# Keep the running sum of a 31 tap depthwise convolution in a PSUM bank, and let four taps read their product's bank

**Trace summary.** The page is one execution under the profiler, slowest core; times in us unless marked ns, Lnnn a source line. Parts: engine busy times, 40 slices in busy tenths (PEclk is TensorE's granted clock), DMA queues, the critical chain, the costliest instruction groups (busy, mean ns, idle before and its releaser), DMA issues.

```text
span 4189.6 us, 40054 instructions
## 1 busy us (share of the span) xinstructions
PE 3663.3 (87%) x15604; PEld 2828.9 (68%) x15604; DVE 2116.6 (51%) x2801; ACT 1456.5 (35%) x1815; POOL 292.9 (7%) x152
## 2 busy tenths in 40 slices
PE   7999778898999886557998899997898888798998
PEld 5886666586887565444776578884686666586886
DVE  7556799644333345543333343334537677534443
ACT  2223226423222444434221232223435455323222
POOL 3000000000000343200221100000000000000000
PEclk9999899899999988767899899999999999898999
DMA  7553112122222111001111122221121111122222
GB/s 286 186 186 105 65 59 82 61 86 76 96 96 86 61 55 41 26 25 31 33 46 43 65 81 96 96 95 63 61 91 55 51 51 51 46 96 71 96 97 74
DMA packets 94110, 331.52 MB, mean 79 GB/s; under 512 B 10448, under 2 KB 11600, under 8 KB 93664
## 3 DMA queue, kind: packets, MB, share of 16 engines
q1 hardware_dynamic: 92336, 325.68, 23.1%
q10 hardware_dynamic: 1584, 3.28, 0.2%
HBM read 326.82 MB, written 2.10 MB: 79 GB/s over the span
## 4 chain that ended last, share of the span: by engine, by line
PE 66%; DVE 22%; ACT 8%; issue 2%; DMA 0%; POOL 0%; SPq 0%; DVEq 0%; ACTq 0%; POOLq 0%
PE bank L371 16%; PE bank L372 16%; PE bank L373 16%; DVE work L1885 7%; PE bank L416 3%; DVE weight_ring_low L1691 2%; PE bank L440 2%; PE bank L442 2%; PE bank L441 2%; PE bank L375 2%; PE bank L780 2%; DVE scratch L1789 2%; DVE work L2473 1%; ACT weight_ring_high L1042 1%; DVE work L1789 1%
## 5 line engine op out<-in xcount | busy, mean ns | idle before, releaser
L371 PE MATMUL bank<-work_split,weight_ring_high 128*128 128x512 f32 x3664 | 1503.8, 410 | 114.7 <-DVE weight_ring_low L1691 93.2
L372 PE MATMUL bank<-work_split,weight_ring_high 128*128 128x512 f32 x3664 | 1451.5, 396 | 0.0
L373 PE MATMUL bank<-work_split,weight_ring_low 128*128 128x512 f32 x3664 | 1448.5, 395 | 0.0
L371 PEld LDWEIGHTS bank<-work_split,weight_ring_high 128*128 128x128 f32 x3664 | 704.6, 192 | 331.8 <-issue 100.3
L1691 DVE TENSOR_TENSOR weight_ring_low<-weight_ring,weight_ring_high 128x1024 fp32r<-128x1024 f32 (+1 forms) x452 | 547.5, 1211 | 558.2 <-ACT weight_ring_high L1042 545.2
L372 PEld LDWEIGHTS bank<-work_split,weight_ring_high 128*128 128x128 f32 x3664 | 704.9, 192 | 154.7 <-issue 16.0
L373 PEld LDWEIGHTS bank<-work_split,weight_ring_low 128*128 128x128 f32 x3664 | 702.8, 192 | 151.7
L1042 ACT ACTIVATE weight_ring_high<-weight_ring 128x1024 fp32r<-128x1024 f32 (+1 forms) x528 | 554.7, 1051 | 678.3 <-PE bank L373 474.7
L1691 POOL TENSOR_TENSOR weight_ring_low<-weight_ring,weight_ring_high 128x1024 fp32r<-128x1024 f32 x76 | 189.0, 2487 | 968.6 <-ACT weight_ring_high L1042 584.2
L440 PE MATMUL bank<-work_split,weight_ring_high 128*128 128x512 f32 x448 | 180.9, 404 | 64.9 <-DVE work_split L1778 45.0
L1885 DVE SCALAR_TENSOR_TENSOR work<-work,vector_columns 128x511 f32<-128x511 f32 (+7 forms) x264 | 194.7, 737 | 9.3
(11 more groups left out here) (333 smaller groups left out, 3337.5 us busy)
## 6 DMA issues: line engine op xcount, KB each, us to landing
weight_ring<-weights SPq DMA_DIRECT2D x504, 512.0 KB, 3.2
work<-ada_w_T SPq DMA_DIRECT2D x72, 512.0 KB, 4.2
weight_ring<-weights SPq DMA_DIRECT2D x24, 384.0 KB, 3.0
weight_ring<-weights SPq DMA_DIRECT2D x24, 256.0 KB, 2.6
work<-x SPq DMA_DIRECT2D x4, 512.0 KB, 11.5
work<-rel_rows ACTq DMA_DIRECT2D x8, 256.0 KB, 2.7
out<-work SPq DMA_DIRECT2D x1, 2048.0 KB, 6.2
constant_columns<-constants SPq DMA_DIRECT2D x1, 1408.0 KB, 8.2
```

What stands on the lines that cost most here:

```text
L371: e.matmul(bank, pair(w[0], at), x, start=first, stop=False)
L372: e.matmul(bank, pair(w[0], at), x_low, start=False, stop=False)
L373: last = e.matmul(bank, pair(w[1], at), x, start=False, stop=end)
```

**Old kernel.**

| what | value |
|---|---|
| median time | 4193.23 us |
| time of the profiled execution | 4191.44 us |
| its span | 4189.6 us |
| TensorE matmul busy | 3663.3 us (87%) |
| VectorE busy | 2116.6 us (51%) |
| ScalarE busy | 1456.5 us (35%) |
| taps L1885, two SBUF operands in `work`, 264 in all | 194.7 us, 737 ns each |
| same operation reading a bank (L1862), 56 in all | 42.1 us, 751 ns each |
| chain that ended last | PE 66%, DVE 22% (DVE L1885 alone 7%), ACT 8% |

**Task.**

```python
def causal_depthwise_conv(x, w, b):            # y[t] = b + sum_j w[k-1-j] * x[t-j], channel by channel
    ...
def first_block(...):
    ...
        proj = u @ w_in
        xr, gr, conf_in, gate_a, gate_b = jnp.split(proj, IN_SPLITS, axis=-1)

        xr = causal_depthwise_conv(xr, rnn_conv_w, rnn_conv_b)          # 4 taps
        hr = rg_lru(xr, rglru_w_r, rglru_b_r, rglru_w_i, rglru_b_i, rglru_lambda)
        ya = (hr * jax.nn.gelu(gr)) @ rnn_w_proj

        glu = conf_in[..., :D_CONV] * jax.nn.sigmoid(conf_in[..., D_CONV:])
        hb = causal_depthwise_conv(glu, conf_dw_w, conf_dw_b)           # CONF_KERNEL = 31 taps
        hb = jax.nn.silu(layer_norm(hb, conf_ln_g, conf_ln_b))
        yb = hb @ conf_w_proj
        merged = jax.nn.sigmoid(gate_a) * ya + jax.nn.sigmoid(gate_b) * yb
        out = merged @ mix_w_out
```

**Change tried.** The bank that held `("glu_gate", 2)` is given to the convolution. All but the last tap of each of the eight tiles read the running sum from that bank and write it there; the last tap writes the result to its SBUF tile, and a copy of 30 columns brings over the ones that this tap doesn't touch. The recurrence's small products rotate over the other three banks. The recurrence's four taps read the product `xr` from its PSUM bank, which VectorE frees after the last of them, and ScalarE's eight copies of it to scratch go.

```diff
--- before.py
+++ after.py
@@ -283,7 +283,8 @@
         if counting:
             self.plan, self.columns, self.split_units, self.split_at = [], 0, [], {}
         self.ada_at = []
-        self.turns, self.occupant = dict.fromkeys(RINGS, 0), [None] * 8
+        self.rings = dict(RINGS, rg=())
+        self.turns, self.occupant = dict.fromkeys(self.rings, 0), [None] * 8
         self.next_high, self.next_low, self.ada_turn = 0, {"VE": 0, "GP": 0}, 0
 
     def t(self, i, n=None):
@@ -325,7 +326,7 @@
 
     def pe_take(self, e, ring, *key):
 
-        i = RINGS[ring][self.turns[ring] % len(RINGS[ring])]
+        i = self.rings[ring][self.turns[ring] % len(self.rings[ring])]
         self.turns[ring] += 1
         if self.occupant[i] is not None and not self.PE.counting:
             e.wait_ge(*self.freed[self.occupant[i]])
@@ -498,6 +499,9 @@
         U, ready = (lambda k: (r(16 + k), r(8 + k))), (lambda k: self.low_ready(k, "mix1", "u"))
         drain(self.pe_first_products(e, "mix1", [((key, k), "w_in", f0 + k) for k in range(4)
                                                  for key, f0 in (("glu_gate", 24), ("glu", 16))], U, ready))
+        self.conv_bank = self.occupant.index(("glu_gate", 2))
+        self.occupant[self.conv_bank] = ("conv",)
+        self.rings["rg"] = [i for i in range(4, 8) if i != self.conv_bank]
         for k in range(4, KD):
             drain(self.pe_product(e, "lin", ("glu_gate", k), "w_in", 24 + k, U, ready))
             drain(self.pe_product(e, "lin", ("glu", k), "w_in", 16 + k, U, ready))
@@ -538,9 +542,9 @@
             u = self.pe_unit(("rglru", k), [("rglru_w_r", k, 0), ("rglru_w_i", k, 0)])
             w = self.pe_weights(e, u)
             e.wait_ge(*self.VE.at("xc", k))
-            e.matmul(self.pe_take(e, "mat", "rg_r", k), pair(w, 0), self.t(40 + k), start=True, stop=True).then_inc(
+            e.matmul(self.pe_take(e, "rg", "rg_r", k), pair(w, 0), self.t(40 + k), start=True, stop=True).then_inc(
                 PE.sem, PE.mark("rg_r", k))
-            e.matmul(self.pe_take(e, "mat", "rg_i", k), pair(w, 1), self.t(40 + k), start=True, stop=True).then_inc(
+            e.matmul(self.pe_take(e, "rg", "rg_i", k), pair(w, 1), self.t(40 + k), start=True, stop=True).then_inc(
                 PE.sem, PE.mark("rg_i", k))
             self.unit_free[u] = PE.sem, PE.count
             yield
@@ -1184,10 +1188,6 @@
                 self.act_highs(e, "glu", k)
         for k in range(KD):
             self.act_highs(e, "xr", k)
-            e.wait_ge(*PE.at("xr", k))
-            e.wait_ge(*(VE.at("xc", k - 2) if k >= 2 else VE.at("glu", KD - 1)))
-            AC.after(e).activation(S[k % 2], self.bank("xr", k), ACT.Copy).then_inc(
-                AC.sem, AC.mark("xr", k, frees=("xr", k)))
         scan = self.act_recurrence(e)
 
         def gates():
@@ -1873,7 +1873,7 @@
                 VE.sem, VE.mark(*((st, "res", f) if last else ()), frees=key))
         return add
 
-    def dve_taps(self, e, out, x, w, b, n_taps, *name, free=None):
+    def dve_taps(self, e, out, x, w, b, n_taps, *name, frees=None):
 
         VE = self.VE
         if b is None:
@@ -1882,9 +1882,27 @@
             VE.after(e).tensor_scalar(out, x, w(n_taps - 1), b, ALU.mult, ALU.add).then_inc(VE.sem, VE.mark())
         for back in range(1, n_taps):
             yield
+            last = back == n_taps - 1
             VE.after(e).scalar_tensor_tensor(out[:, back:T], x[:, 0:T - back], w(n_taps - 1 - back), out[:, back:T],
                                              ALU.mult, ALU.add).then_inc(
-                VE.sem, VE.mark(*(name if back == n_taps - 1 else ())))
+                VE.sem, VE.mark(*(name if last else ()), frees=frees if last else None))
+        yield
+
+    def dve_taps_in_bank(self, e, k, x, out):
+
+        AC, VE, bank, n = self.AC, self.VE, self.banks[self.conv_bank], CONF_TAPS
+        w = lambda back: self.v("conf_dw_w", (n - 1 - back) * 8 + k)
+        if k == 0:
+            e.wait_ge(*AC.at("glu_gate", 2))
+        VE.after(e).tensor_scalar(bank, x, w(0), self.v("conf_dw_b", k), ALU.mult, ALU.add).then_inc(VE.sem, VE.mark())
+        for back in range(1, n - 1):
+            yield
+            VE.after(e).scalar_tensor_tensor(bank[:, back:T], x[:, 0:T - back], w(back), bank[:, back:T], ALU.mult,
+                                             ALU.add).then_inc(VE.sem, VE.mark())
+        yield
+        VE.after(e).tensor_copy(out[:, 0:n - 1], bank[:, 0:n - 1]).then_inc(VE.sem, VE.mark())
+        VE.after(e).scalar_tensor_tensor(out[:, n - 1:T], x[:, 0:T - n + 1], w(n - 1), bank[:, n - 1:T], ALU.mult,
+                                         ALU.add).then_inc(VE.sem, VE.mark("hb", k, frees=("conv",)))
         yield
 
     def dve_block1(self, e):
@@ -1936,8 +1954,7 @@
         GLU, HB, XC, GR, GA, GB = (lambda k, o=o: t(o + k) for o in (24, 32, 40, 48, 56, 64))
         def conf_conv():
             for k in range(KD):
-                yield from self.dve_taps(e, HB(k), GLU(k), lambda j, k=k: self.v("conf_dw_w", j * 8 + k),
-                                         self.v("conf_dw_b", k), CONF_TAPS, "hb", k)
+                yield from self.dve_taps_in_bank(e, k, GLU(k), HB(k))
         conv = conf_conv()
         for k in range(KD):
             if k >= 4:
@@ -1954,9 +1971,9 @@
             self.lows(e, VE, "xr", k)
             for _ in range(4):
                 next(conv)
-            e.wait_ge(*AC.at("xr", k))
-            drain(self.dve_taps(e, XC(k), S[k % 2], lambda j, k=k: self.v("rnn_conv_w", j * 8 + k),
-                                self.v("rnn_conv_b", k), 4, "xc", k))
+            e.wait_ge(*PE.at("xr", k))
+            drain(self.dve_taps(e, XC(k), self.bank("xr", k), lambda j, k=k: self.v("rnn_conv_w", j * 8 + k),
+                                self.v("rnn_conv_b", k), 4, "xc", k, frees=("xr", k)))
         scan = self.dve_recurrence(e)
 
         def between():
```

**After the run.** Run time stayed within half a per cent, up by 0.19%.

The changed kernel takes 4201.51 us, the median of 20 runs (4198.39 to 4206.95), against 4193.62 us for the kernel before, also 20 runs (4188.71 to 4198.95). The ratio is 1.0019 with a 95% interval of 1.0013 to 1.0025, so the kernel lost between 5 and 10 us.

What follows compares the result with a forecast made beforehand. The prediction took VectorE to set the pace where the change acts. Its terms, 3.3 + 1.6 - 11.6 - 0.7 = -7.4 us, gave about 4185.8 us, predicted as 4186 us with a range of 4172 to 4202 us.

Steps and rivals of the forecast that it cites:

- VectorE paces the stage, and what it pays arrives whole: From 475 to 560 us VectorE is busy 79.80 of 85 us; its savings or costs reach the end nearly whole.
- Writing the sum to a bank saves 30 to 60 ns a tap, -11.6 us: 232 VectorE taps write a bank, estimated 30 to 60 ns shorter each: 232 x 0.05 = -11.6 us.
- Reading the running sum from a bank saves 3 ns a tap, -0.7 us: VectorE taps with the bank as the sum's source, 747 against 750 ns: 232 x 0.003 = -0.7 us.
- The starting copies cost 205 ns more each, +3.3 us: 16 scaled copies starting sums go from 546 to 751 ns with a bank: up to +3.3 us.
- The narrow copies, +1.6 us: Eight added narrow copies of about 0.2 us each on VectorE cost +1.6 us.
- ScalarE's eight copies were off the path: Removing eight ScalarE copies of 0.6 us was taken as off the path; ScalarE idled 46.9 us before them.
- Three banks are enough for the recurrence: The recurrence's three remaining banks should suffice, since a tile's small products are read long before the next but one.
- The side argued for: Faster by over 0.2%, chance 0.47, about -7.4 us; within 0.2% had 0.35 and slower 0.18.

Runs made afterwards that it cites:

- the convolution's bank alone: Changed kernel with ScalarE copying xr to scratch again and the recurrence's taps reading that copy; against the kernel before: 4198.93 us, ratio 1.0011.
- the taps' sums alone: Convolution's sum in the bank, xr copied as before, starts written to SBUF, narrow copies left out; against the kernel before: 4196.16 us, ratio 1.0006.

**Why the prediction was wrong.**

The main cause: while the two convolutions run, VectorE goes from instruction to instruction (its trace shows one wait, of 0.46 us, between the first tap, at 464.1 us, and 768 us of the kernel before), so what its instructions take is paid, and the change made 16 of them 0.265 us longer and added eight. An instruction that multiplies one tensor by a column and adds another column took 547 ns with tensor and output in SBUF and 811 to 814 ns with either one in a PSUM bank; that is 4.2 us for the 16 that start a sum, the eight 30 column copies are 1.8 us, and 232 taps that write a bank are 0.9 us: 7.0 us by instruction. The stretch from the first gated tile to the first product after the gelu, which holds both convolutions, grew from 319.48 to 325.73 us, by 6.25; VectorE's busy time in it grew by 6.52 us and its idle time shrank by 0.27. By the medians the kernel lost 7.9 us (5 to 10).

- **VectorE paces the stage, and what it pays arrives whole: right.** Doing each of the 16 starting copies twice made the stretch 13.62 us longer for 13.5 us of extra instructions, and the kernel went to 4212.65 us.
- **Writing the sum to a bank saves 30 to 60 ns a tap, -11.6 us: wrong, and the step that failed.** The tap with 511 columns took 755 ns with its sum in the bank and 751 ns in SBUF. With only these 232 taps' sums in the bank the stretch grew by 0.88 us, where the estimate would have shortened it by 11.6. A tap that only writes the bank took 759 ns, so the write costs 8 ns and saves none. The estimate was carried over from ScalarE, where a copy from a bank takes 597 ns and one within SBUF 632; that compares reads, on another engine, and the two rows also write different types (float32 and fp32r). VectorE's own rows gave no such hint: a sum of two tensors takes 688 ns with a bank among its inputs and 692 without. The Trainium skill, "PSUM — Partial Sum Buffer", in the table of what engines may access, says of ScalarE's writes that they are faster to PSUM than to SBUF and says nothing of the kind of VectorE's. By that, a tap's write was to be priced for VectorE alone, and the 755 against 751 ns show no gain there; no run here has ScalarE write a bank.
- **Reading the running sum from a bank saves 3 ns a tap, -0.7 us: right.** The last tap of a tile, which reads the bank and writes SBUF, took 717 ns against 721, so by an estimate from these eight taps and the eight at 759 ns, 232 such reads give back 0.9 us of the 1.9 us that 232 writes cost at 8 ns.
- **The starting copies cost 205 ns more each, +3.3 us: right in kind, a quarter too small.** The 751 ns row taken for it has one column operand, the start has two, and the start takes 811 to 814. The term is 4.2 us.
- **The narrow copies, +1.6 us: right**, 1.8 us with gaps.
- **ScalarE's eight copies were off the path: right.** Taking them away with the recurrence's taps on the bank left the stretch 2.06 us longer, which is the eight slower starts and nothing besides; ScalarE only idled longer, its busy time in the stretch falling from 126.10 to 121.30 us.
- **Three banks are enough for the recurrence: right.** With the convolution's bank alone, and so with the smaller ring, the stretch grew by 4.15 us, no more than its instructions (4.85 us); and from 560 to 790 us of the changed kernel all the waits that TensorE's trace shows are for low parts of VectorE, none for a bank.
- **The side argued for:** with 0 ns for the write the same sum gives 3.3 + 1.6 - 0.7 = +4.2 us. The prediction names that case (about 4197 us), and still puts 0.47 on a gain that rested on one number which no row of VectorE showed, and 0.18 on slower. The measured 4201.51 us lies inside the stated range, which reached up to 4202; the time moved the other way.

What doubles the start's rate in SBUF is visible in the kernel before. These are VectorE's groups by shape over the whole span: a scaled copy in SBUF, the same operation out of a bank, and plain copies out of a bank, at several widths.

```profile
L2241 DVE TENSOR_SCALAR work<-work,small 128x512 f32<-128x512 f32 x8 | 3.9, 487 | 0.3
...
L2241 DVE TENSOR_SCALAR work<-work,small 128x256 f32<-128x256 f32 x8 | 2.8, 354 | 0.3
...
L2271 DVE TENSOR_SCALAR work<-bank,small 128x128 f32<-128x128 f32 x16 | 5.6, 351 | 10.3 <-PE bank L775 9.7
...
L2204 DVE COPY work<-bank 128x128 f32<-128x128 f32 x4 | 1.2, 291 | 4.6 <-PE bank L704 4.4
...
L2326 DVE COPY work<-bank 128x512 f32<-128x512 f32 x1 | 0.7, 691 | 0.1
```

In SBUF (487 - 354) / 256 = 0.52 ns a column, out of a bank (691 - 291) / 384 = 1.04 ns a column, and for the scaled copy, with the 751 ns that it takes out of a bank at 512 columns, (751 - 351) / 384 = 1.04 too. Over 512 columns the difference is 266 ns, just what the start lost. The taps had no such rate to lose: with two tensor inputs they go at 1.03 ns a column in SBUF already, (751 - 721) / 29. The Trainium skill, "VectorE: DVE Perf Modes", section "Why PSUM operands drop a tier", says that the doubled rate of a one-tensor operation in float32 needs both SBUF read ports, and that an operand in PSUM takes it away; the trace agrees where the input is in the bank (811 ns) and shows the same loss where only the output is (814 ns).

What stays open: about 1.7 us between the 6.25 us of the stretch and the 7.9 us of the medians. The interval of the medians (5 to 10 us) holds both. Outside the stretch the profiled executions of the six kernels took 3868.8 to 3876.9 us in no order with the change: 3870.1 before, 3874.0 with the whole change, 3868.8 with the convolution's bank alone and 3876.9 with the taps' sums alone. Such a spread hides 1.7 us, so the runs can't say whether anything outside the stretch was lost. VectorE's instructions sum to 0.7 us more than the stretch grew, and two of its waits account for that: 0.46 us ahead of the gated tile at 529.33 us of the kernel before is gone after the change, and a wait for ScalarE's high part shrank from 1.98 to 1.74 us.

```profile
529.33 0.69 DVE L1949 TENSOR_TENSOR work<-scratch,bank 128x512 f32<-128x512 f32 x1 [0.46 <-DVE weight_ring_low L1691]
...
770.23 1.23 DVE L1691 TENSOR_TENSOR weight_ring_low<-weight_ring,weight_ring_high 128x1024 fp32r<-128x1024 f32 x1 [1.98 <-ACT weight_ring_high L1042]
...
775.56 1.23 DVE L1691 TENSOR_TENSOR weight_ring_low<-weight_ring,weight_ring_high 128x1024 fp32r<-128x1024 f32 x1 [1.74 <-ACT weight_ring_high L1046]
```

(The last line is of the changed kernel.) Why the 0.46 us is gone was not tested.

**What to carry to other kernels.**

A buffer's home changes the price of an instruction by its form: here, on VectorE, the one-tensor scaled copy in float32 lost its doubled rate as soon as input or output was in a PSUM bank (547 ns to 811 or 814 for 512 columns), and two-tensor operations changed by 8 ns at most. Before moving a running sum, list the instructions of each form that touch it, also those that start and end it, and price each by a row of the same engine and form. Taking work off an idle engine (here 4.9 us of ScalarE) was worth nothing, while the nanoseconds added to the one that paces the stage were paid.

**What the runs showed of the hardware that was not expected.**

- A tap that reads and writes its running sum in a bank takes 755 ns at 511 columns against 751 in SBUF; the last tap, which reads the bank and writes SBUF, takes 717 against 721 at 482 columns. The write into the bank costs about 8 ns (759 against 751, with the sum read from SBUF) and the read from it gives back 4: the two halves of the access have opposite signs.
- The start loses the doubled rate even when its tensor input is in SBUF and only the output is in the bank: 814 ns, as long as with the input there (811).
- A second column operand costs about 60 ns: scaled copies with a bank took 751 ns with one and 811 to 814 with two, in SBUF 487 and 547.
